# Raw fp32 expert weights on column groups of TensorE, in place of high and low parts

## The chip, the cores, the metric

The kernel runs on one core of one Trainium2 chip. The metric is device time in microseconds, from the first instruction to the end of the program. Lower is better.

## What is computed

One layer of a diffusion trunk for two groups of tokens, 128 prompt tokens and 512 sample tokens of width 1024: a mixing part (convolution, attention, Fourier mixing, gates, output projection), and then a mixture of 16 experts, all in fp32. Only the experts matter here:

```python
cap = CAPACITY_FACTOR * S // N_EXPERTS            # 64 of 512 sample tokens, 16 of 128 prompt tokens
gate, idx = lax.top_k(aff.transpose(0, 2, 1), cap)
xs = jax.vmap(lambda hb, ib: hb[ib])(h, idx)
gg = jnp.einsum('becd,edf->becf', xs, p['w_e_gate'])
uu = jnp.einsum('becd,edf->becf', xs, p['w_e_up'])
y = jnp.einsum('becf,efd->becd', jax.nn.silu(gg) * uu, p['w_e_down']) * gate[..., None]
```

Each expert has three weights of 1024 x 1024 fp32, 4 MB each. Its 80 rows (64 sample, 16 prompt) are added back to the tokens at their indices, and a last RMS norm follows.

## The kernel before

Every engine has its own program, written out by hand, and semaphores order them. Up to about 670 us run the mixing part and its weights; then VectorE picks the tokens of all experts; from 702 us on the experts follow one after the other.

An expert is cut into 12 units of 1 MB of weights (`EXPERT_UNITS`, lines 105 to 115): four for gate, four for up, four for down, interleaved so that one half of the 1024 hidden columns is done before the other. SP loads unit k of each expert into the buffer `w2[k]` (line 490); there are 12 buffers, and it waits until the low part of the same unit of the expert before has been made (`e_lo`, line 480). A gate or up unit is 512 rows by 512 columns, so its pieces in memory are 2 KB long; a down unit is 256 full rows, 4 KB pieces.

TensorE multiplies in the format fp32r, which keeps fewer bits than fp32. So every operand is split: ScalarE casts a unit to its high part (`e_hi_unit`, line 957), VectorE subtracts to get the low part (`e_lo_unit`, line 1505), and `mm3` (lines 1595 to 1597) makes three passes: high by high, high by low, low by high. The halves `h2r` and `l2r` have three buffers each. The tokens and the hidden rows are split the same way (`x_hi`, `x_lo`, `h_hi`, `h_lo`). The stationary operand is 128 x 80 (all 80 rows of the expert), the moving one 128 x 512 of the weights, so an expert takes 12 x 12 = 144 passes.

Around them: POOL gathers the 80 tokens of the next expert into `xe` (line 605) once this expert's have been transposed; TensorE transposes them in eight pieces (`turn_tokens`, line 2065) between units 9 and 10 of the expert before; ScalarE applies SiLU (line 1033), VectorE multiplies gate by up (`gated`, line 1519), TensorE transposes the hidden rows (`turn_h`, line 2098), and after the down units VectorE weights the result (line 1561) and POOL adds it to the tokens in DRAM with a scatter (line 619), one expert at a time. After the last expert, the tokens are read back, and the final norm is made on ScalarE (squares), POOL (root) and VectorE (line 1529), for the last expert's rows last (lines 1583 to 1588).

Two other places in the kernel already multiply raw fp32: line 1651 (the modulation, 32 stationary columns, a matmul for each of four column groups of the array, 256 columns wide) and line 1942 (128 x 128 by 512). In the trace each raw fp32 matmul is two records.

Of the kernel before, what the change touches and what calls it, by code (L numbers as in the profile page):

```python
# [14 lines left out]
F32 = mybir.dt.float32  # L15
# [6 lines left out]
P = 128  # L22
D = 1024
# [74 lines left out]
def freed(n):  # L98
# [11 lines left out]
def expert_unit(k):  # L110

    name, ch, r = EXPERT_UNITS[k]
    if ch is None:
        return name, slice(256 * r, 256 * r + 256), slice(0, D)
    return name, slice(512 * r, 512 * r + 512), slice(512 * ch, 512 * ch + 512)
# [41 lines left out]
def trunk(nc, a, outs, consts, scratch):  # L157
# [23 lines left out]
    with ExitStack() as ctx:  # L181
# [21 lines left out]
        gateT = place(ctx, "gateT", [M_E, E_N])  # L203
# [104 lines left out]
        with ExitStack() as p2:  # L308
            w2_r = place(p2, "w2_r", [P, 2, UN])
            h2r_a = place(p2, "h2r_a", [P, 2, UN], F32R)  # L310
            w2_a = place(p2, "w2_a", [P, 7, UN])
            h2r_b = place(p2, "h2r_b", [P, UN], F32R)
            l2r_a = place(p2, "l2r_a", [P, UN], F32R)
            xe = place(p2, "xe", [M_E, D])
            l2r_b = place(p2, "l2r_b", [P, 2, UN], F32R)
            w2_b = place(p2, "w2_b", [P, 3, UN])
            xTh = place(p2, "xTh", [P, DC, M_E], F32R)
            xTl = place(p2, "xTl", [P, DC, M_E], F32R)
            sg = place(p2, "sg", [M_E, D])
            hTh2 = place(p2, "hTh2", [P, DC, M_E], F32R)  # L320
            hTl2 = place(p2, "hTl2", [P, DC, M_E], F32R)
            ye = place(p2, "ye", [M_E, D])
            g2r = place(p2, "g2r", [M_E, D])
        fin = w2_a[:, 2:5, :].rearrange("p k (j d) -> p (k j) d", j=2)
        xq = fin[0:M_E, TT, :]
        fjunk = w2_a[:, 5, 0:D]
        FIN_ORDER = [1, 2, 3, 4, 0]
        FIN_FREE = 5
# [46 lines left out]
        e_hi = sem("e_hi"); e_lo = sem("e_lo"); e_unit = sem("e_unit")  # L375
        e_col = sem("e_col"); e_x = sem("e_x"); e_xt = sem("e_xt"); e_xh = sem("e_xh"); e_xl = sem("e_xl")
        e_sg = sem("e_sg"); e_h = sem("e_h"); e_ht = sem("e_ht"); e_hh = sem("e_hh"); e_hl = sem("e_hl")
# [23 lines left out]
        w2 = [w2_r[:, SLOT[U_OF[("out", 2)]], :], w2_r[:, SLOT[U_OF[("out", 3)]], :]] + [w2_a[:, i, :] for i in (2, 3, 4, 5, 6, 0, 1)]  # L401
        w2 += [w2_b[:, i, :] for i in range(3)]
        h2r = [h2r_a[:, 0, :], h2r_a[:, 1, :], h2r_b[:, :]]
        l2r = [l2r_a[:, :], l2r_b[:, 0, :], l2r_b[:, 1, :]]
# [35 lines left out]
        def _(sp):  # L440
# [34 lines left out]
            def expert(e):  # L475
                for k in range(12):
                    name, rows, cols = expert_unit(k)
                    src = a[name][0, at(e), rows, cols].rearrange("o (c p) n -> p (o c) n", p=P)
                    if not (isinstance(e, int) and e == 0):
                        sp.wait_ge(e_lo, 12 * e + (k - 11))  # L480
                    elif k < 2:
                        lo_ready(sp, U_OF[("out", 2 + k)])
                    elif k == 2:
                        unit_used(sp, N_U - 1)
                    elif k == 9:
                        sp.wait_ge(s_hst[3], 16)
                        sp.wait_ge(s_xst, 16 * TT)
                        sp.wait_ge(s_t2, 2 * TT)
                        sp.wait_ge(s_hx, 2)
                    sp.dma_start(w2[k].rearrange("p (c n) -> p c n", n=src.shape[2]), src).then_inc(e_w[k], 16)  # L490

            expert(0)
            with sp.Fori(1, E_N) as e:
                expert(e)

            sp.wait_ge(e_lo, 12 * (E_N - 1) + FIN_FREE)
# [10 lines left out]
        def _(gp):  # L507
# [99 lines left out]
            gather(0)  # L607

            def expert(e, last):
                if not last:  # L610
                    gp.wait_ge(e_xt, 2 * e + 2)
                    gather(e + 1)
# [4 lines left out]
                gp.wait_ge(e_y, 2 * e + 2)  # L617
                step()
                gp.indirect_dma_start(acc_d, bass.IndirectOffsetOnAxis(idx_s[:, 0:1], 0), ye[:, :], None,
                                      compute_op=ALU.add).then_inc(e_add, 16)  # L620

            gp.wait_ge(s_xst, 16 * TT)
            expert(0, False)
            with gp.Fori(1, E_N - 1) as e:
                expert(e, False)
# [3 lines left out]
            gp.wait_ge(e_lo, 12 * (E_N - 1) + FIN_FREE)  # L629
# [31 lines left out]
        def _(act):  # L661
# [291 lines left out]
            def e_hi_unit(e, k):  # L953
                act.wait_ge(e_w[k], 16 * e + 16)
                if not (isinstance(e, int) and e == 0 and k < 3):
                    act.wait_ge(e_unit, 12 * e + (k - 2))
                act.copy(h2r[k % 3], w2[k]).then_inc(e_hi, 1)  # L957

# [54 lines left out]
            e_hi_unit(0, 0)  # L1013
            store_h(4)
            for k in (1, 2):
                e_hi_unit(0, k)
            act.dma_start(fgbc, a["final_norm_g"].rearrange("(o d) -> o d", o=1).to_broadcast([P, D])).then_inc(s_fg, 16)
            act.dma_start(g2r[0:CAP_S, :], mods_d[1:2, 3 * D:4 * D].to_broadcast([CAP_S, D])).then_inc(s_g2, 16)
            act.dma_start(g2r[CAP_S:M_E, :], mods_d[0:1, 3 * D:4 * D].to_broadcast([CAP_P, D])).then_inc(s_g2, 16)

            def x_hi(n):

                for hf in range(2):
                    act.wait_ge(e_xt, 2 * n + (hf + 1))
                    act.copy(xTh[:, 4 * hf:4 * hf + 4, :],
                             bank[6 + hf][:, 0:4 * M_E].rearrange("p (c t) -> p c t", c=4)).then_inc(e_xh, 1)

            def silu(e, hf):

                act.wait_ge(e_unit, 12 * e + (4 * hf + 2))  # L1030
                if not (isinstance(e, int) and e == 0) and hf == 0:
                    act.wait_ge(e_ht, 2 * e)
                act.activation(sg[:, 512 * hf:512 * hf + 512], bank[hf][0:M_E, :], ACT.Silu).then_inc(e_sg, 1)

            def h_hi(e, hf):

                act.wait_ge(e_ht, 2 * e + (hf + 1))
                act.copy(hTh2[:, 4 * hf:4 * hf + 4, :],
                         bank[hf][:, 0:4 * M_E].rearrange("p (c t) -> p c t", c=4)).then_inc(e_hh, 1)

            def final_square(i):
                t = FIN_ORDER[i]
                act.wait_ge(e_lo, 12 * (E_N - 1) + FIN_FREE + 1)
# [5 lines left out]
            def expert(e, last):  # L1049
                e_hi_unit(e, 4)  # L1050
                silu(e, 0)
                for k in (5, 6, 7):
                    e_hi_unit(e, k)
                h_hi(e, 0)
                e_hi_unit(e, 8)
                silu(e, 1)
                e_hi_unit(e, 9)
                if last:
                    final_square(0)
                e_hi_unit(e, 10)  # L1060
                if last:
                    final_square(1)
                h_hi(e, 1)
                e_hi_unit(e, 11)
                if not last:
                    e_hi_unit(e + 1, 0)
                    x_hi(e + 1)
                    for k in (1, 2, 3):
                        e_hi_unit(e + 1, k)

            x_hi(0)
            e_hi_unit(0, 3)
# [6 lines left out]
            for i in range(2, TT):  # L1079
                final_square(i)  # L1080
            for hf in range(2):
                act.wait_ge(e_y, 2 * E_N + 1 + hf)
# [8 lines left out]
        def _(dve):  # L1091
# [396 lines left out]
            link(dve.tensor_copy(gateT[0:CAP_S, :], val_b))  # L1488
            dve.tensor_tensor(pick_a, val_a, gateT[0:CAP_S, :], ALU.is_ge)
# [5 lines left out]
            dve.tensor_tensor(gateT[0:CAP_S, :], gateT[0:CAP_S, :], val_a, ALU.max)  # L1495
            dve.tensor_copy(gateT[CAP_S:M_E, :], bank[2][CAP_S:M_E, E_N:2 * E_N])
# [6 lines left out]
            def e_lo_unit(e, k):  # L1503
                dve.wait_ge(e_hi, 12 * e + (k + 1))
                dve.tensor_tensor(l2r[k % 3], w2[k], h2r[k % 3].bitcast(F32),  # L1505
                                  ALU.subtract).then_inc(e_lo, 1)

            def x_lo(e):
                for hf in range(2):
                    dve.wait_ge(e_xh, 2 * e + (hf + 1))  # L1510
                    dve.tensor_tensor(xTl[:, 4 * hf:4 * hf + 4, :], bank[6 + hf][:, 0:4 * M_E].rearrange("p (c t) -> p c t", c=4),  # L1511
# [664 lines left out]
```

## Time and profile before

| | |
|---|---|
| median of 3 runs | 1271.66 us (1271.61 to 1273.93) |
| profiled execution | 1271.71 us |
| its span, first to last instruction | 1269.9 us |
| granted TensorE clock, mean | 0.974 |
| TensorE busy (matmuls) | 1193.8 us, 94% |
| VectorE, ScalarE, POOL busy | 907.7, 612.9, 299.0 us |
| moved by DMA | 301.32 MB |

The page of the profile gives busy times, a strip of 40 slices over the span, the DMA queues, the chain of work that ended last, and the costliest groups of instructions. A matmul's record is longer than the time it holds the array, since it includes the way through it; so the distance from one start to the next is what it costs. PEld are the weight loads of TensorE, which overlap with its matmuls. A clock of 1.00 is 2.4 GHz, 0.50 is 1.2 GHz. Shapes such as 128*80 128x512 read: 128 rows and 80 columns held in the array, 128 x 512 moved through it. "x16" merges records of one line that follow each other.

### The profile page before, as it was taken

The page shows a single profiled execution, that of the slowest core. Times are in us where ns is not written, and L with a number is a line of the kernel's source. Part 1 is how long each engine was busy: PE and PEld are TensorE (multiplying, and loading weights), DVE is VectorE, ACT ScalarE, POOL GpSimd, SP SyncE. Part 2 cuts the span into 40 slices and gives each one's busy share as a digit, 9 for nine tenths or more (in the row PEclk, how much of TensorE's full clock was granted, in tenths as well). Part 3 has the DMA queues.
Part 4 walks back from the last instruction along what each step waited for, and adds up shares of the span by engine and source line. Part 5 has one row for each costly group of instructions (what it writes and reads, how often), then busy time and mean ns, then how long its engine had stood idle before and what let it go on. Part 6 is the DMA issues. An engine that isn't in the chain of part 4 may idle for free.

```text
span 1269.9 us, 18889 instructions
## 1 busy us (share of the span) xinstructions
PE 1193.8 (94%) x7359; PEld 968.2 (76%) x7359; DVE 907.7 (71%) x1029; ACT 612.9 (48%) x688; POOL 299.0 (24%) x204
## 2 busy tenths in 40 slices
PE   4899999999999999999993899999999999999995
PEld 3688799989988999999992566666666666666663
DVE  3599656457765326227557599999999999999996
ACT  3321231224442224123113577777777777777774
POOL 1041001004432223323203022221112222222224
PEclk9899999999999899999996899999999999999998
DMA  9875528231112112254339999999999999999985
GB/s 322 281 209 169 183 67 199 67 107 40 64 34 67 34 67 67 70 180 150 102 117 335 378 346 382 390 381 381 381 381 379 379 379 379 381 381 381 381 321 179
DMA packets 156522, 301.32 MB, mean 237 GB/s; under 512 B 7059, under 2 KB 61335, under 8 KB 156466
## 3 DMA queue, kind: packets, MB, share of 16 engines
q1 hardware_dynamic: 145894, 271.23, 59.7%
q0 software_dynamic: 3872, 12.78, 4.6%
q10 hardware_dynamic: 6700, 16.51, 3.6%
q8 instruction: 42, 0.69, 0.2%
q14 instruction: 14, 0.11, 0.0%
HBM read 285.41 MB, written 15.08 MB: 237 GB/s over the span
## 4 chain that ended last, share of the span: by engine, by line
PE 87%; DVE 6%; DMA 3%; issue 1%; ACT 1%; POOL 0%; SPq 0%; ACTq 0%; POOLq 0%; DVEq 0%
PE bank L1595 17%; PE bank L1596 16%; PE bank L1597 16%; PE bank L1619 5%; PE bank L1621 5%; PE bank L1622 5%; PE bank L1620 5%; PE bank L1624 5%; PE bank L1623 5%; DMA wring<-in_w_ada 2%; DVE fa L1120 2%; PE bank L1882 2%; PE bank L1935 1%; PE bank L2065 1%; PE bank L1867 1%
## 5 line engine op out<-in xcount | busy, mean ns | idle before, releaser
L1595 PE MATMUL bank<-h2r_a,xTh 128*80 128x512 f32 x384 | 152.3, 397 | 1.0 <-DVE xTl L1511 1.0
L597 POOL TENSOR_TENSOR half<-half 1x1 f32<-1x1 f32 x33 | 69.8, 2114 | 348.1 <-DVE ye L1561 345.2
L957 ACT CAST h2r_a<-w_a 128x2048 fp32r<-128x2048 f32 x64 | 122.5, 1914 | 57.6 <-PE bank L1597 57.6
L1597 PE MATMUL bank<-h2r_a,xTl 128*80 128x512 f32 x384 | 150.3, 391 | 0.0
L526 POOL TENSOR_TENSOR lring<-wring,hring 128x2048 fp32r<-128x2048 f32 x20 | 95.3, 4763 | 170.4 <-ACT hring L668 170.4
L1596 PE MATMUL bank<-l2r_b,xTh 128*80 128x512 f32 x320 | 125.7, 393 | 0.0
L1505 DVE TENSOR_TENSOR l2r_b<-w_a,h2r_b 128x2048 fp32r<-128x2048 f32 x48 | 110.3, 2299 | 17.8 <-ACT h2r_b L957 17.8
L1120 DVE SCALAR_TENSOR_TENSOR fa<-fa,cwT 128x655 f32<-128x655 f32 x120 | 121.7, 1045 | 1.4
L1619 PE MATMUL bank<-hTh,hring 128*128 128x320 f32 x320 | 105.4, 329 | 2.7 <-ACT xg_f L674 1.6
L957 ACT CAST h2r_b<-w_a 128x2048 fp32r<-128x2048 f32 x48 | 91.8, 1913 | 31.9 <-PE bank L1597 31.9
L1620 PE MATMUL bank<-hTh,hring 128*128 128x320 f32 x320 | 100.1, 313 | 0.0
L1621 PE MATMUL bank<-hTl,hring 128*128 128x320 f32 x320 | 100.1, 313 | 0.0
L1622 PE MATMUL bank<-hTl,hring 128*128 128x320 f32 x320 | 100.0, 312 | 0.0
L1623 PE MATMUL bank<-hTh,lring 128*128 128x320 f32 x320 | 99.9, 312 | 0.0
L1624 PE MATMUL bank<-hTh,lring 128*128 128x320 f32 x320 | 99.7, 312 | 0.0
L668 ACT CAST hring<-wring 128x2048 fp32r<-128x2048 f32 (+1 forms) x29 | 54.8, 1890 | 77.5 <-PE bank L1624 52.3
L1595 PEld LDWEIGHTS bank<-h2r_a,xTh 128*80 128x80 f32 x384 | 57.1, 149 | 33.4 <-DVE xTl L1511 1.3
L1597 PEld LDWEIGHTS bank<-h2r_a,xTl 128*80 128x80 f32 x384 | 57.3, 149 | 32.5 <-issue 0.7
L1505 DVE TENSOR_TENSOR l2r_a<-w_a,h2r_a 128x2048 fp32r<-128x2048 f32 x32 | 72.9, 2277 | 7.3 <-ACT h2r_a L957 7.3
L1505 DVE TENSOR_TENSOR l2r_b<-w_a,h2r_a 128x2048 fp32r<-128x2048 f32 x32 | 73.2, 2287 | 6.7 <-ACT h2r_a L957 6.7
L1596 PE MATMUL bank<-l2r_a,xTh 128*80 128x512 f32 x192 | 76.4, 398 | 0.0
L1596 PE MATMUL bank<-l2r_b,hTh 128*80 128x512 f32 x192 | 75.3, 392 | 0.0
(363 smaller groups left out, 3127.3 us busy)
## 6 DMA issues: line engine op xcount, KB each, us to landing
w_a<-in_w_e_up SPq DMA_DIRECT2D x64, 1024.0 KB, 13.6
w_b<-in_w_e_down SPq DMA_DIRECT2D x48, 1024.0 KB, 13.1
w_r<-in_w_e_gate SPq DMA_DIRECT2D x32, 1024.0 KB, 11.8
w_a<-in_w_e_gate SPq DMA_DIRECT2D x32, 1024.0 KB, 13.6
wring<-in_w_in SPq DMA_DIRECT2D x20, 1024.0 KB, 5.2
w_a<-in_w_e_down SPq DMA_DIRECT2D x16, 1024.0 KB, 13.7
fa<-in_w_ada SPq DMA_DIRECT2D x14, 1024.0 KB, 8.4
wring<-in_w_ada SPq DMA_DIRECT2D x10, 1024.0 KB, 12.0
```

The costliest lines, as they stand in the source:

```text
L957: act.copy(h2r[k % 3], w2[k]).then_inc(e_hi, 1)
L1120: ins = dve.scalar_tensor_tensor(Y[:, c, :], U[:, c, k:k + Y_N], cwT[:, c, k:k + 1], Y[:, c, :], ALU.mult, ALU.add)
L1505: dve.tensor_tensor(l2r[k % 3], w2[k], h2r[k % 3].bitcast(F32), ALU.subtract).then_inc(e_lo, 1)
L1595: pe.matmul(out, lh, rh, start=start, stop=False)
L1596: pe.matmul(out, lh, rl, start=False, stop=False)
L1597: return pe.matmul(out, ll, rh, start=False, stop=stop)
L1619: pe.matmul(b0, a_h, xh[:, c, t0], start=st, stop=False)
L1620: pe.matmul(b1, a_h, xh[:, c, t1], start=st, stop=False)
L1621: pe.matmul(b0, a_h, xl[:, c, t0], start=False, stop=False)
L1622: pe.matmul(b1, a_h, xl[:, c, t1], start=False, stop=False)
L1623: pe.matmul(b0, a_l, xh[:, c, t0], start=False, stop=en)
L1624: last = pe.matmul(b1, a_l, xh[:, c, t1], start=False, stop=en)
```

## The change

- The experts' weights are multiplied as raw fp32, as they land. The casts and subtractions of weights, tokens and hidden rows are gone, with their buffers.
- All units are 256 full rows (4 KB pieces): q = 1, 0, 2, 3 for gate, then for up, then 0 to 3 for down.
- The array is used in column groups. The 64 sample rows are the stationary operand on two groups of 64 columns, each with its own 512 weight columns; the prompt rows, padded from 16 to 32, on four groups of 32 columns, each with its own 256 weight columns. Per 128 rows of a unit that is 2 matmuls of 512 and 4 of 256 columns. In a unit both sample chunks come first, then both prompt chunks.
- Results lie in PSUM by group, so SiLU, product and weighting work on 128 partitions (samples) and 4 x 16 (prompt); the weighting has 6 instructions instead of 2, the hidden rows are turned in 6 transposes of 128 columns.
- The next expert's first gate unit runs ahead of this expert's down units, one half before and one half after the transposes of the hidden rows. The token transposes move to between units 5 and 6.
- A weight buffer is released when its matmuls are done (`e_unit`). The gather of tokens runs two experts ahead.
- The squares and scalings of the final norm come before the last weighting on VectorE.

```diff
-EXPERT_UNITS = [("w_e_gate", 0, 0), ("w_e_gate", 0, 1), ("w_e_up", 0, 0), ("w_e_up", 0, 1),
-                ("w_e_gate", 1, 0), ("w_e_gate", 1, 1), ("w_e_up", 1, 0), ("w_e_up", 1, 1)]
-EXPERT_UNITS += [("w_e_down", None, q) for q in range(4)]
+EXPERT_UNITS = [(name, q) for name in ("w_e_gate", "w_e_up") for q in (1, 0, 2, 3)]
+EXPERT_UNITS += [("w_e_down", q) for q in range(4)]
+M_PAD = CAP_S + 32
+def used(e, k):
+    return 12 * e + (k + (2 if k >= 8 and not (isinstance(e, int) and e == E_N - 1) else 1))
...
+            for k in range(12):
+                if k == 0:
+                    unit_used(sp, U_OF[("conv", 1)])
+                elif k in (2, 3):
+                    lo_ready(sp, U_OF[("out", k)])
+                elif k == 4:
+                    unit_used(sp, N_U - 1)
+                load(0, k)
+            sp.wait_ge(e_unit, 1)
+            load(0, 0, 1)
+            def expert(e, last):
+                for k in range(1, 8):
+                    sp.wait_ge(e_unit, 12 * e + (k - 11))
+                    load(e, k)
+                if not last:
+                    sp.wait_ge(e_unit, 12 * e + (-3))
+                    load(e, 0, 1)
+                for k in range(8, 12):
+                    sp.wait_ge(e_unit, 12 * e + (k - 10))
+                    load(e, k)
...
+            def expert(e):
+                gp.wait_ge(e_xt, 2 * e + 4)
+                gather(e + 2)
+                scatter(e)
...
+            def weighted(e):
+                for g in range(2):
+                    rows = slice(CAP_S * g, CAP_S * g + CAP_S)
+                    dve.scalar_tensor_tensor(ye[0:CAP_S, 512 * g:512 * g + 512], bank[4][rows, :], gate_s[rows, at(e)],
+                                             g2_s[rows, :], ALU.mult, ALU.mult).then_inc(e_y, 1)
+                    for j in (2 * g, 2 * g + 1):
+                        rows = slice(32 * j, 32 * j + CAP_P)
+                        dve.scalar_tensor_tensor(ye[CAP_S:M_E, 256 * j:256 * j + 256], bank[5][rows, 0:256], gate_p[rows, at(e)],
+                                                 g2_p[rows, :], ALU.mult, ALU.mult).then_inc(e_y, 1)
...
+            def product(e, k, weight_s, weight_p, c):
+                name, q = EXPERT_UNITS[k]
+                out_s, out_p = {"w_e_gate": (bank[0], bank[2]), "w_e_up": (bank[1], bank[3]), "w_e_down": (bank[4], bank[5])}[name]
+                w = w2[k].rearrange("p (c n) -> p c n", c=2)[:, c, :]
+                st, en = k % 4 == 0 and c == 0, k % 4 == 3 and c == 1
+                if weight_s is not None:
+                    for g in range(2):
+                        last = pe.matmul(out_s[64 * g:64 * g + 64, :], weight_s, w[:, 512 * g:512 * g + 512], start=st, stop=en)
+                if weight_p is not None:
+                    for g in range(4):
+                        last = pe.matmul(out_p[32 * g:32 * g + 32, 0:256], weight_p, w[:, 256 * g:256 * g + 256], start=st, stop=en)
+                return last
             def gate_up(e, k):
+                pe.wait_ge(e_w[k], 16 * e + 16)
+                for c in range(2):
+                    product(e, k, x_s(k, c), None, c)
+                for c in range(2):
+                    last = product(e, k, None, x_p(k, c), c)
                 last.then_inc(e_unit, 1)
+            def first_gate(e, c):
...
+                last = product(e, 0, x_s(0, c), x_p(0, c), c)
+                if c == 1:
+                    last.then_inc(e_unit, 1)
...
             def expert(e, last):
-                pe.wait_ge(e_xl, 2 * e + 2)
-                for k in range(5):
+                pe.wait_ge(e_xh, 3 * e + 2)
+                gate_up(e, 1)
+                pe.wait_ge(e_xh, 3 * e + 3)
+                for k in range(2, 6):
                     gate_up(e, k)
...
                 if not last:
                     turn_tokens(e + 1)
+                gate_up(e, 6)
+                last_up(e)
+                if not last:
+                    first_gate(e + 1, 0)
+                turn_h(e)
+                if not last:
+                    first_gate(e + 1, 1)
...
+                pe.wait_ge(e_hh, 2 * e + 1)
+                for k in range(8, 12):
+                    down(e, k)
```

(`last_up` is `gate_up` of unit 7 with a semaphore after the sample chunks; `down` has the same order as `gate_up`.)

## Rows read from the trace of the kernel before

**Rows 1.** Busy time by stretch: us and records per engine, clock, DMA share, GB/s

```profile
1000.00:1100.00 100.00, 100.00 (x471) 65.50 (x470) 91.57 (x59) 73.72 (x53) 23.94 (x17) 1.00 1.04 383
```

**Rows 2.** Waits, 740 to 1230: who waited for whom, us in total, times, longest

```profile
ACT h2r_a L957 <- PE bank L1597: 83.4, 115, 0.9
```

**Rows 3.** TensorE's timeline, experts 9 and 10: start, length, what, count

```profile
1009.15 0.72 PE L2065 MATMUL bank<-ident,xe 80*128 80x80 f32 x8
1009.67 0.43 PE L1595 MATMUL bank<-h2r_a,hTh 128*80 128x512 f32 x1
...
1043.35 0.44 PE L2065 MATMUL bank<-ident,xe 80*128 80x80 f32 x4
```

**Rows 4.** Busy time by stretch: 2 KB pieces, 4 KB pieces

```profile
795.00:803.00 8.00, 8.00 (x39) 5.27 (x38) 7.54 (x5) 5.66 (x5) 0.00 (x0) 1.00 1.04 381
805.00:813.00 8.00, 8.00 (x36) 5.17 (x35) 7.16 (x6) 5.59 (x5) 0.00 (x0) 1.00 1.02 410
```

**Rows 5.** Groups by line, 740 to 1230: busy us, mean ns, idle before

```profile
L957 ACT CAST h2r_a<-w_a 128x2048 fp32r<-128x2048 f32 x58 | 111.0, 1914 | 48.3 <-PE bank L1597 48.3
...
L1519 DVE TENSOR_TENSOR sg<-sg,bank 80x512 f32<-80x512 f32 x28 | 18.9, 674 | 0.0
...
L1038 ACT CAST hTh<-bank 128x320 fp32r<-128x320 f32 x28 | 11.8, 421 | 16.0 <-PE bank L2098 16.0
```

**Rows 6.** TensorE's timeline: a raw fp32 product of 512 columns, full width

```profile
437.47 1.02 PE L1942 MATMUL bank<-fa,ones 128*128 128x512 f32 x2
438.33 0.38 PE L1943 MATMUL bank<-fa,ones 128*128 128x128 f32 x2
```

**Rows 7.** TensorE's timeline: raw fp32 on four column groups

```profile
72.42 0.31 PE L1624 MATMUL bank<-hTh,lring 128*128 128x320 f32 x1
72.66 1.07 PE L1651 MATMUL bank<-fa 128*32 128x256 f32 x16
73.55 0.59 PE L1660 MATMUL bank<-fa 128*2 128x256 f32 x2
74.07 0.41 PE L1619 MATMUL bank<-hTh,hring 128*128 128x320 f32 x1
74.32 0.31 PE L1620 MATMUL bank<-hTh,hring 128*128 128x320 f32 x1
```

**Rows 8.** TensorE's timeline: 128 rows to 64 rows

```profile
304.68 0.39 PE L1882 MATMUL bank<-fa,pT 128*128 128x64 f32 x2
304.99 0.70 PE L1857 MATMUL bank<-fa 64*128 64x256 f32 x4
```

**Rows 9.** TensorE's timeline: transposes of 128 columns

```profile
307.71 0.82 PE L1867 MATMUL bank<-ident,sp 128*128 128x128 f32 x6
308.36 0.27 PE L1890 MATMUL bank<-ident,o 128*128 128x128 f32 x1
```

**Rows 10.** Timeline of the start of expert 0, and landing times of xe

```profile
693.94 1.07 POOL L605 DMA_INDIRECT xe<-scratch_h,idx_g  x1 [0.26 <-issue]
...
702.19 1.33 PE L2065 MATMUL bank<-ident,xe 80*128 80x80 f32 x8 [10.37 <-DMA xe<-scratch_h,idx_g]
...
704.56 0.71 PE L1595 MATMUL bank<-h2r_a,xTh 128*80 128x512 f32 x1 [1.04 <-DVE xTl L1511]
...
DMA to landing us min/median/max: 6.5/6.7/8.2
```

**Rows 11.** Timeline of the end

```profile
1254.20 1.41 DVE L1561 SCALAR_TENSOR_TENSOR ye<-bank,gateT,g2r 80x512 f32<-80x512 f32 x2 [1.27 <-PE bank L1597]
...
1256.73 3.67 DVE L1529 SCALAR_TENSOR_TENSOR w_a<-w_a,stat,fa 128x1024 f32<-128x1024 f32 x3
...
1257.86 2.59 POOL L643 TENSOR_TENSOR stat<-stat 80x1 f32<-80x1 f32 x1 [3.34 <-ACT w_a L1084]
...
1260.54 0.19 POOL L645 TENSOR_SCALAR stat<-stat 80x1 f32<-80x1 f32 x1
```

**Rows 12.** Busy time by stretch: in a fall of the clock

```profile
47.00:54.00 7.00, 5.30 (x22) 5.24 (x23) 6.53 (x14) 1.85 (x3) 0.00 (x0) 0.52 1.09 350
```

More of the change, by code:

```diff
@@ L473, in _, with load @@
                 unit(u)
[L475 to L496, printed above, removed]
+            def load(e, k, ahead=0):
+                name, q = EXPERT_UNITS[k]
+                src = a[name][0, ahead:][at(e), 256 * q:256 * q + 256, :].rearrange("o (c p) n -> p (o c) n", p=P)
+                sp.dma_start(w2[k].rearrange("p (c n) -> p c n", c=2), src).then_inc(e_w[k], 16)
+            for k in range(12):
[18 more added lines that the diff above has]
+                    load(e, k)
+            with sp.Fori(1, E_N - 1) as e:
+                expert(e, False)
+            expert(E_N - 1, True)
+            sp.wait_ge(e_unit, used(E_N - 1, FIN_USED))
             sp.wait_ge(e_add, 16 * (E_N - 1))
@@ L605, in gather, with scatter @@
                 gp.indirect_dma_start(xe[:, :], None, h2_d, bass.IndirectOffsetOnAxis(idx_g[:, 0:1], 0)).then_inc(e_x, 16)
[L607 to L612, printed above, removed]
+            def scatter(e):
                 if not (isinstance(e, int) and e == 0):
@@ L620, in expert @@
                                       compute_op=ALU.add).then_inc(e_add, 16)
+            def expert(e):
+                gp.wait_ge(e_xt, 2 * e + 4)
+                gather(e + 2)
+                scatter(e)
+            gather(0)
+            gp.wait_ge(e_xt, 2)
+            gather(1)
             gp.wait_ge(s_xst, 16 * TT)
-            expert(0, False)
-            with gp.Fori(1, E_N - 1) as e:
-                expert(e, False)
+            expert(0)
+            with gp.Fori(1, E_N - 2) as e:
+                expert(e)
+            scatter(E_N - 2)
             gp.wait_ge(e_add, 16 * (E_N - 1))
@@ new lines, in silu, with hidden @@
+            def silu(e):
+                act.wait_ge(e_unit, used(e, 3))
+                if not (isinstance(e, int) and e == 0):
+                    act.wait_ge(e_ht, 2 * e)
+                act.activation(sg[:, 0:512], bank[0][:, :], ACT.Silu).then_inc(e_sg, 1)
+                act.activation(sg[:, 512:768], bank[2][:, 0:256], ACT.Silu).then_inc(e_sg, 1)
+            def hidden(e):
+                act.wait_ge(e_ht, 2 * e + 1)
+                act.copy(hT_s[:, :, :, :].rearrange("p s g t -> p (s g t)"), bank[1][:, :]).then_inc(e_hh, 1)
+                act.wait_ge(e_ht, 2 * e + 2)
+                act.copy(hT_p[:, :, :, :].rearrange("p s g t -> p (s g t)"), bank[3][:, 0:256]).then_inc(e_hh, 1)
@@ new lines, in last_up @@
+            def last_up(e):
+                pe.wait_ge(e_w[7], 16 * e + 16)
+                product(e, 7, x_s(7, 0), None, 0)
+                product(e, 7, x_s(7, 1), None, 1).then_inc(e_up, 1)
+                product(e, 7, None, x_p(7, 0), 0)
+                product(e, 7, None, x_p(7, 1), 1).then_inc(e_unit, 1)
+            def first_gate(e, c):
+                if c == 0:
+                    if not (isinstance(e, int) and e == 0):
+                        pe.wait_ge(e_sg, 2 * e)
+                    pe.wait_ge(e_w[0], 16 * e + 16)
+                    pe.wait_ge(e_xh, 3 * e + 1)
+                last = product(e, 0, x_s(0, c), x_p(0, c), c)
+                if c == 1:
+                    last.then_inc(e_unit, 1)
@@ L2081, in down @@
             def down(e, k):
[L2083 to L2086 removed]
+                q = EXPERT_UNITS[k][1]
+                pe.wait_ge(e_w[k], 16 * e + 16)
                 for c in range(2):
[L2088 to L2091 removed]
@@ new lines, in down, with turn_h @@
+                for c in range(2):
+                    fc = 2 * q + c
+                    last = product(e, k, None, hT_p[:, fc % 2, fc // 2, :], c)
+                last.then_inc(e_unit, 1)
+            def turn_h(e):
+                for out, n, at_, x in ((bank[1], 4, 0, 1), (bank[3], 2, 512, 2)):
+                    pe.wait_ge(e_h, 2 * e + x)
+                    for c in range(n):
+                        ins = pe.transpose(out[:, c * P:(c + 1) * P], sg[:, at_ + c * P:at_ + (c + 1) * P], ident[:, :])
+                    ins.then_inc(e_ht, 1)
```

253 lines of the change are left out of this document (81 added, 172 removed).

## The prediction

> **What bounds the kernel now.** I read the stretches first. Through the expert stage TensorE is busy in every microsecond at full clock, VectorE 92%, ScalarE 74%, and the 16 DMA engines stand at 1.04, so two resources look full [rows 1]. The waits decide between them: the longest wait of an engine for work on this path is ScalarE's, 83.4 us, for matmuls to free a half buffer; no weight load is waited for, and TensorE waits for nothing [rows 2]. So TensorE sets the pace. Its timeline gives the period: eight token transposes from 1009.15 to 1009.67 (0.065 to 0.07 each), the same again from 1043.35 [rows 3]. One expert costs 34.20 us; less 16 transposes x 0.069 = 1.1, that is 144 passes of 0.230.
>
> The DMA engines are the runner-up. In stretches of 2 KB pieces alone (gate, up) they move 381 GB/s, in 4 KB pieces alone (down) 410 [rows 4]. With a share of 1.04 throughout, DMA needs about the whole 34.2 us per expert today, and only the 12 buffers hide its delays.
>
> **What goes.** 12 casts of 1.91 us on ScalarE [rows 5] and as many subtractions on VectorE per expert. Neither is on the path, so that alone is worth nothing in the loop. Of TensorE, the 144 passes go.
>
> **What comes on TensorE, per expert.** A raw fp32 matmul is two records. Two records of 512 columns take 0.86 us (L1942 at 437.47 to L1943 at 438.33), so 0.429 each [rows 6]. Does work on column groups overlap? L1651 is the same operation as the new prompt product: 32 stationary columns, 256 moving, four groups. Its 16 records start in 0.89 us (72.66 to 73.55) [rows 7]. One after the other they would take 16 x 0.216 = 3.5 us. So the four groups run wholly side by side: four rounds of 0.216 us, two for each set of four matmuls. I take the two groups of 64 to do the same. Then a unit is 4 x 0.429 (samples) + 4 x 0.216 (prompt) = 2.58 us, and 12 units 30.96 us. Were this all, 34.2 would become about 32.2 with transposes.
>
> **The switches.** This is where I think the gain goes. In [rows 7], L1624 needs 320/2.4 = 0.133 us of streaming, yet L1651 starts 0.24 after it: 0.106 us of nothing. Its first round then takes 0.024 longer (0.89 against 4 x 0.216), since the weights cannot be loaded ahead. The way back, L1660 to L1619: two records of 0.213 from 73.55 end at 73.98, L1619 starts 74.07 (0.095 of nothing), and the next one comes 0.25 later for 0.133 of streaming (0.104 more, with a usual 0.014 taken off). The other change of shape looks alike: two records of 64 columns from 304.68, 0.11 in all, and L1857 with 64 rows starts at 304.99, up to 0.15 of nothing after the weight load [rows 8]. An entry thus costs 0.13 us into 32 columns, 0.20 into 128, and for 64 I take the gap of 0.095 plus 0.05, between the loads of 32 and 128 columns. The trace has no change between 64 and 32 columns at full rows; its bounds are nothing and 0.15 plus the load [rows 8]; I take what the nearest rows show [rows 7], 0.10.
>
> The Trainium skill (TensorEngine Tiling (Array Packing), Tiling Modes) lists 128x64 and 128x32 as different modes and says that changing the mode, not the tile, drains the engine. By it each samples-to-prompt change drains; by the reading that only full-array work drains, no price would fall due. The rows on 128 to 32 and back agree with the drain; 64 to 32 no row shows.
>
> The change alternates: every unit is samples, prompt; the first gate unit is samples, prompt, samples, prompt. That is 13 entries into 64 and 13 into 32 columns, plus 2 into full width (token and hidden transposes): 13 x 0.145 + 13 x 0.13 + 2 x 0.20 = 3.98 us. Transposes: 8 x 0.069 + 6 x 0.109 (L1867: six from 307.71 to the next start at 308.36 [rows 9]) = 1.21. Sum: 30.96 + 3.98 + 1.21 = 36.15 us per expert, against 34.20: +1.95, over 16 experts **+31.2 us**.
>
> **The chain through the hidden rows.** From the last up product to the transposes TensorE has the prompt product and half of the next gate unit, 0.99 + 1.0 + 0.56 = 2.5 us; the gating takes 0.68 (L1519) and handovers of some 0.2 each [rows 5], done at 1.0. The copy of 512 columns (0.43 for 320, so 0.65) hides under the other half, 1.57 us. No stall in the loop. In the last expert no gate unit follows, and about 1.7 us show.
>
> **DMA after.** All pieces are now 4 KB: 12.58 MB at 410 GB/s is 30.7 us, plus about 2.3 for gather and scatter (the 34.2 us hold 2.0 beyond 8.39/381 + 4.19/410 = 32.2; I round up, since the queue may lag) gives 33.0 per expert [rows 4]. Below 36.15, and a buffer is released at its matmul, up to 12 units ahead. So loads are hidden. SP has only loads behind each of its waits, in order of release. POOL's gather two experts ahead waits for transposes that TensorE makes after unit 5, and the scatter behind it is due 15 us later. ScalarE's token copies wait for the same transposes and stand ahead of the hidden copies, which come later still: nothing.
>
> **Start.** In expert 0, TensorE waits 10.4 us for the gathered tokens and starts at 702.19, the first product at 704.56 after copy and low part [rows 10]. The low part (0.5 to 1.0 us) goes: -1. The gather landed 8.2 us after its issue, where 6.5 to 6.7 is usual [rows 10]; two of ten weight units now load earlier, and three no longer stand at 688, so I give it -3 (0 to -5). The half clock until about 7 us after the restart stays.
>
> **End.** After the last matmul come ye 1.41, two additions, squares, and POOL's sum of one column, 2.59 us where such an operation takes 0.18 to 0.2, beside three VectorE scalings that wait until then [rows 11]. Those scalings now come earlier: -2.4. The weighting becomes 6 instructions instead of 2: four small ones at about 0.35, +1.4. Together -1.0.
>
> **Sum.** 31.2 - 1 - 3 + 1.7 - 0.2 (expert 15 has no token entry) - 1.0 = +27.7 on the span of 1269.9: 1297.6. The profiled run took 1271.71, 1.8 above its span, and agrees with the median of 1271.66: **1299.5 us**, 2.2% slower.
>
> **Rivals.**
> *Cheap switches.* If a change between 64 and 32 columns costs nothing, the 26 entries between them (3.6 us) go: 36.15 - 3.6 = 32.55, -1.65 per expert: -26 - 3.5 = about 1242 us. DMA at 33.0 for 15 experts (495) still fits into 16 x 32.55 (521). For it: the four groups of L1651 run side by side without loss, so the array serves its parts separately. Against: every change of shape in [rows 7] and [rows 8] shows a gap. Half the price gives 1271: the 26 entries decide the sign at about 0.07 us each. Chance 0.08 for all of it, 0.12 for about half (1247 to 1283), two thirds of it faster.
> *The groups of 64 don't overlap.* 24 chunks x 0.86 more per expert is +20.6, x 16 = +330: about 1630. Against: [rows 7]. Chance 0.03.
> The Trainium skill (TensorE: Matmul & The Clock Gate, Part 3) gives 2.38 times for three column groups, not 3. As a mechanism here that would stretch 30.96 to 39 us, about 1430; [rows 7] show four groups at four times, so it shares that 0.03.
> *The clock.* TensorE falls from an unbroken stream to 31 + 1.2 of 36 us. From 47 to 54 us, with 5.3 of 7 us busy, the clock was 0.52 [rows 12]; each such fall would cost 3 us. At 90% busy I don't expect it: 0.04, 1310 to 1400.
> *It binds as forecast*: 0.73, 1283 to 1318, whose upper end is 0.15 us for each gap.
>
> The range reaches into the half-price case: 1262 to 1318. A measurement tells about 0.2% (2.5 us) from no change. Faster 0.08 + 0.08 = 0.16; same 0.02; slower 0.73 + 0.04 + 0.03 + 0.02 = 0.82, the 0.02 being the rest of the half price.
>
> **What would show it.** Token transposes 36.1 us apart (32.5 if switches are free); in a unit, 1.72 us of samples records, a gap near 0.1, 0.89 of prompt records, a gap; the 64-wide records in pairs within 0.01 us; no wait for e_w loads, landing times that don't grow; the first product near 700.6; POOL's last sum near 0.2 us. I am wrong if the gap from prompt to samples is under 0.07 us, if pairs of 64 are 0.43 apart, or if TensorE waits for weights.

## The result, and the profile after

| | before | changed kernel |
|---|---|---|
| median | 1272.8 us (1271.61 to 1274.04, 4 runs) | 1303.4 us (1302.26 to 1304.37, 4 runs) |
| ratio | 1 | 1.0241, 95% interval 1.0227 to 1.0255 |
| span of the profiled execution | 1269.9 us | 1302.6 us |
| TensorE / VectorE / ScalarE, 1000 to 1100 | 100 / 92 / 74% | 100 / 14 / 8% |
| period of an expert | 34.20 us | 36.22 us |

The change costs 2.4%. 1299.5 us was predicted, with a range of 1262 to 1318; on the span +27.7 us was predicted. The profiled execution is the longest of its four (1304.37 us), so its span stands 32.7 us above that of before, while the medians stand 30.6 apart.

The busy times of the stretch that [rows 1] show for before (us and records of TensorE, its weight loads, VectorE, ScalarE and POOL, then clock, DMA share, GB/s), and the waits between 740 and 1230 us, longest first:

```profile
1000.00:1100.00 100.00, 100.00 (x838) 32.98 (x834) 13.61 (x24) 7.64 (x21) 9.45 (x18) 1.00 1.01 365
```

```profile
POOL half L598 <- DVE ye L1514: 321.8, 14, 23.0
ACT sg L1032 <- PE bank L2042: 291.2, 14, 20.8
DVE ye L1510 <- PE bank L2042: 212.7, 14, 15.2
DVE sg L1501 <- PE bank L2039: 207.9, 13, 16.2
```

VectorE and ScalarE now wait nearly all the time for TensorE, and TensorE waits for nobody. It was the bound and still is, so the 24 casts and subtractions per expert were taken off two engines that set no pace.

TensorE's timeline of the changed kernel (start, length, line, what, records). Two starts of the token transposes (L2027) give the period: 1014.70 to 1050.92, 36.22 us. Below them two units; L2039 is the sample product (64 stationary columns), L2042 the prompt product (32):

```profile
1014.70 0.77 PE L2027 MATMUL bank<-ident,xe 80*128 80x80 f32 x8
1050.92 0.77 PE L2027 MATMUL bank<-ident,xe 80*128 80x80 f32 x8
```

```profile
1003.22 1.94 PE L2039 MATMUL bank<-w_m,xT 128*64 128x512 f32 x8
1005.09 1.07 PE L2042 MATMUL bank<-w_m,xT 128*32 128x256 f32 x16
1006.09 1.94 PE L2039 MATMUL bank<-w_m,xT 128*64 128x512 f32 x8
1007.96 1.07 PE L2042 MATMUL bank<-w_m,xT 128*32 128x256 f32 x16
```

Read the starts, not the lengths: from samples to prompt 1.87 us, where 4 x 0.429 = 1.72 is streaming; from prompt to samples 1.00, where 4 x 0.216 = 0.86 is streaming. So 0.15 and 0.14 us of each stretch are spent on the change of width, 0.29 per unit. The columns themselves run side by side as forecast: eight records of 512 columns in 1.72 us are two at a time, 16 of 256 in 0.86 are four at a time.

### The profile page after: what moved, and what is told of

It reads as the page before. It is cut to its first block, busy times and chain, and to the rows that moved or that the text cites. A ratio compares the mean times of both kernels' runs of the same rounds, so it can differ in the third digit from the quotient of the medians.

```text
span 1302.6 us, 22735 instructions
## 1 busy us (share of the span) xinstructions
PE 1226.8 (94%) x9631; PEld 801.0 (61%) x9631; DVE 481.1 (37%) x842; ACT 250.4 (19%) x512; POOL 220.0 (17%) x204
## 4 chain that ended last, share of the span: by engine, by line
PE 88%; DVE 5%; DMA 3%; issue 1%; POOL 1%; ACT 1%; SPq 0%; ACTq 0%; POOLq 0%; DVEq 0%
PE bank L2039 28%; PE bank L2042 15%; PE bank L1581 5%; PE bank L1582 5%; PE bank L1583 5%; PE bank L1586 5%; PE bank L1585 5%; PE bank L1584 5%; PE bank L1557 3%; PE bank L1559 3%; PE bank L1558 3%; DMA wring<-in_w_ada 2%; DVE fa L1112 2%; PE bank L1844 1%; PE bank L2094 1%
## 5 line engine op out<-in xcount | busy, mean ns | idle before, releaser
L2039 PE MATMUL bank<-w_m,xT 128*64 128x512 f32 x768 | 186.0, 605 | 0.0
L2039 PE MATMUL bank<-w_m,hT_s 128*64 128x512 f32 x512 | 124.0, 605 | 0.3 <-issue 0.3
L1510 DVE SCALAR_TENSOR_TENSOR ye<-bank,gate_s,g_s 64x512 f32<-64x512 f32 x32 | 24.0, 749 | 228.5 <-PE bank L2042 227.9
L2042 PE MATMUL bank<-w_m,xT 128*32 128x256 f32 x1536 | 102.8, 385 | 0.0
L2039 PEld LDWEIGHTS bank<-w_m,xT 128*64 128x64 f32 x768 | 46.6, 136 | 89.4 <-issue 88.2
L2042 PEld LDWEIGHTS bank<-w_m,xT 128*32 128x32 f32 x1536 | 40.1, 109 | 94.4 <-issue 77.9
L2039 PEld LDWEIGHTS bank<-w_m,hT_s 128*64 128x64 f32 x512 | 31.1, 136 | 62.9 <-issue 62.9
L2042 PE MATMUL bank<-w_m,hT_p 128*32 128x256 f32 x1024 | 68.5, 385 | 0.0
L2039 PE MATMUL bank<-w_c,xT 128*64 128x512 f32 x256 | 66.6, 620 | 0.0
L1581 PEld LDWEIGHTS bank<-hTh,hring 128*128 128x128 f32 x320 | 61.6, 193 | 8.1 <-issue 4.6
L598 POOL TENSOR_TENSOR half<-half 1x1 f32<-1x1 f32 x33 | 6.0, 183 | 353.8 <-DVE ye L1514 349.3
```

The source lines that it names most:

```text
L1581: pe.matmul(b0, a_h, xh[:, c, t0], start=st, stop=False)
L2039: last = pe.matmul(out_s[64 * g:64 * g + 64, :], weight_s, w[:, 512 * g:512 * g + 512], start=st, stop=en)
L2042: last = pe.matmul(out_p[32 * g:32 * g + 32, 0:256], weight_p, w[:, 256 * g:256 * g + 256], start=st, stop=en)
```

## The experiments

**How the period depends on the number of changes of width.** The first four runs leave the streaming time as it is and only change the order, or the width, of the products. I count an entry each time that TensorE goes over to 64 or to 32 stationary columns, from the other width or from the transposes; the changed kernel has 26 per expert.

*alternate*: every second unit has its prompt product first, so that two stretches of one width meet.

```diff
+                for prompt in ((True, False) if k in (2, 4, 6) else (False, True)):
+                    for c in range(2):
+                        last = product(e, k, None, x_p(k, c), c) if prompt else product(e, k, x_s(k, c), None, c)
...
-                last = product(e, 0, x_s(0, c), x_p(0, c), c)
+                product(e, 0, None, x_p(0, c), c)
+                last = product(e, 0, x_s(0, c), None, c)
...
+                for prompt in ((True, False) if k in (9, 11) else (False, True)):
```

> The changed kernel with every second unit in the order prompt, samples (units 2, 4, 6, 9, 11 and both halves of the first gate unit), so that the tile width changes 15 times per expert instead of 26; nothing else differs. Theory of the switches (0.14 us each, from the changed kernel's trace: 0.136 from prompt to samples, 0.152 from samples to prompt): the period falls from 36.22 by 11 x 0.144 to 34.64 us, the time from 1303.4 to about 1278. Rival, that the surplus over the 31 us of streaming comes from unit boundaries (waits on semaphores, many short instructions): the period stays at 36.2, the time at 1303.

Measured: 1279.71 us (1279.58 to 1281.55), 1.0061 times before (1.0044 to 1.0077).

*grouped*: the sample products of several units together, then their prompt products.

```diff
+                for k in (2, 3):
+                    landed(e, k)
+                    samples(e, k)
+                for k in (1, 2, 3):
+                    prompts(e, k).then_inc(e_unit, 1)
+                for k in range(4, 8):
+                    landed(e, k)
+                    prompts(e, k)
+                if not last:
+                    turn_tokens(e + 1)
+                for k in range(4, 8):
+                    samples(e, k).then_inc(e_unit, 1)
...
+                for k in range(8, 12):
+                    landed(e, k)
+                    prompts(e, k)
+                for k in range(8, 12):
+                    samples(e, k).then_inc(e_unit, 1)
```

> The changed kernel with the samples of several units together and then their prompts: gate S123 P123, up P4567, token transposes, up S4567, next first gate unit S, hidden transposes, P of it, down P then S. 4 changes of width per expert instead of 26. Theory of the switches: 36.22 - 22 x 0.144 = 33.05 us per expert, with up to 0.3 of stall behind the hidden transposes 33.1 to 33.4; about 1256 us, faster than the kernel before. Weights are needed in bursts of four now, and DMA needs some 33.0 us per expert: if it binds, TensorE waits for weights in the trace and the period is 33.5 to 34.2 (1262 to 1272). Rival of unit boundaries: 36.2, 1303.

Measured: 1257.3 us (1255.57 to 1259.04), 0.9881 times before (0.9865 to 0.9898). With the same products and the same operands as the changed kernel, it beats the kernel before by 1.2%.

*one_width*: the prompt product runs on two groups of 64 columns, so nothing changes width but the transposes. Its stationary rows there are the samples' (edits of `x_p` and `down`, not shown), so the kernel leaves out the prompt's expert results.

```diff
-                    for g in range(4):
-                        last = pe.matmul(out_p[32 * g:32 * g + 32, 0:256], weight_p, w[:, 256 * g:256 * g + 256], start=st, stop=en)
+                    for g in range(2):
+                        last = pe.matmul(out_p[64 * g:64 * g + 64, 0:256], weight_p, w[:, 256 * g:256 * g + 256], start=st, stop=en)
```

> The changed kernel with the prompt's product made on two groups of 64 columns, with the samples' stationary rows, 256 moving columns each: same streaming time, no change of width at all except around the transposes. It leaves out the prompt's expert results (half of their columns isn't computed, the rest is of other rows). Theory of the switches: the starts from samples to prompt lie 1.72 us after the first sample record and the period falls to 36.22 - 24 x 0.144 = 32.8 us, about 1249 us, unless weights (33.0 us per expert) are late at the end. Rival, that narrow or grouped matmuls as such have surplus: 35 to 36.2, 1285 to 1303. It has half the prompt records, so a rival of too many instructions would expect the gain here too, but not in the two runs before.

Measured: 1252.02 us (one run).

*by_chunk*: each chunk of 128 rows has its sample and then its prompt product, in all units but the last up unit; the same edit in `down` is not shown.

```diff
                 for c in range(2):
                     product(e, k, x_s(k, c), None, c)
-                for c in range(2):
                     last = product(e, k, None, x_p(k, c), c)
```

> The changed kernel with samples and prompt alternating per chunk of 128 rows, as in the first gate unit: 46 changes of width instead of 26. Theory of the switches: 36.22 + 20 x 0.144 = 39.1 us per expert, about 1350 us. Rival of unit boundaries: 36.2, 1303.

Measured: 1349.34 us (one run).

The token transposes in the timelines of *grouped*, *one_width*, *alternate* and *by_chunk*, in this order, two starts of each:

```profile
1020.20 0.77 PE L2026 MATMUL bank<-ident,xe 80*128 80x80 f32 x8
1053.25 0.77 PE L2026 MATMUL bank<-ident,xe 80*128 80x80 f32 x8
```

```profile
1018.29 0.77 PE L2027 MATMUL bank<-ident,xe 80*128 80x80 f32 x8
1051.06 0.77 PE L2027 MATMUL bank<-ident,xe 80*128 80x80 f32 x8
```

```profile
1001.52 0.77 PE L2027 MATMUL bank<-ident,xe 80*128 80x80 f32 x8
1036.15 0.77 PE L2027 MATMUL bank<-ident,xe 80*128 80x80 f32 x8
```

```profile
998.97 0.77 PE L2027 MATMUL bank<-ident,xe 80*128 80x80 f32 x8
1038.07 0.77 PE L2027 MATMUL bank<-ident,xe 80*128 80x80 f32 x8
```

| kernel | entries per expert | period, us | difference per entry |
|---|---|---|---|
| one_width | 2 | 32.77 | |
| grouped | 4 | 33.05 | 0.14 |
| alternate | 15 | 34.63 | 0.144 |
| changed kernel | 26 | 36.22 | 0.145 |
| by_chunk | 46 | 39.10 | 0.144 |

Five kernels lie on one line with a slope of 0.144 us. The price is thus one of each change and independent of how much work lies between two changes. It isn't that of changing the stationary operand or the result bank: *one_width* changes both as often, only at one width, and there samples and prompt follow each other in exactly their streaming time. Its timeline, 0.86 and 1.72 us from start to start:

```profile
1012.17 1.03 PE L2042 MATMUL bank<-w_m,xT 128*64 128x256 f32 x8
1013.03 1.89 PE L2039 MATMUL bank<-w_m,xT 128*64 128x512 f32 x8
1014.75 1.03 PE L2042 MATMUL bank<-w_m,xT 128*64 128x256 f32 x8
```

The rivals with cheap switches, as a whole and at half the price, fall with this. So does the reading that only full-array work drains. The Trainium skill (TensorEngine Tiling (Array Packing), Tiling Modes), which has a drain for each change of mode and 128x64 and 128x32 as two modes, agrees with the five periods.

**What raw fp32 costs without column groups.** *raw_full* is the kernel before with one raw product in place of the three passes. The casts stay as copies, off the path; the same edit in the down units and the types of the buffers are not shown:

```diff
-                    last = mm3(out, xTh[:, 4 * r + c, :], xTl[:, 4 * r + c, :], wh[:, c, :], wl[:, c, :],
-                               r == 0 and c == 0, r == 1 and c == 3)
+                    last = pe.matmul(out, xTh[:, 4 * r + c, :], wh[:, c, :], start=r == 0 and c == 0, stop=r == 1 and c == 3)
```

> The kernel before with raw fp32 operands in the expert products but no column groups: one full-width matmul of 80 stationary columns and 512 moving ones in place of the three passes of the high and low parts (the casts and subtractions stay as copies of fp32 and no longer matter to the result). It prices the first half of the change alone. Two records of 0.429 us for each 512 columns instead of three passes of 0.23: 48 x 0.86 = 41.2 us and 1.1 of transposes, 42.3 per expert against 34.2, so 1271.7 + 16 x 8.1 = 1402 us. A theory in which a raw fp32 matmul costs no more than the three passes gives 1272 or less.

Measured: 1403.28 us (one run). Two starts of the token transposes in its timeline, 42.32 us apart, and a unit of eight records (four products) that takes 3.43 us, 0.43 per record:

```profile
997.79 0.72 PE L2065 MATMUL bank<-ident,xe 80*128 80x80 f32 x8
1040.11 0.72 PE L2065 MATMUL bank<-ident,xe 80*128 80x80 f32 x8
```

```profile
1012.08 3.60 PE L2077 MATMUL bank<-h2r_b,xTh 128*80 128x512 f32 x8
1015.51 7.03 PE L2077 MATMUL bank<-h2r_a,xTh 128*80 128x512 f32 x16
```

So the change is two changes. Raw fp32 alone makes the kernel 130 us slower; the column groups, with the rest of the change, give back 100 of it as they are written, and 146 where the products are grouped by width.

**The start.** *held* puts off the last four loads of expert 0:

```diff
                 elif k == 4:
                     unit_used(sp, N_U - 1)
+                elif k == 8:
+                    sp.wait_ge(e_x, 16)
                 load(0, k)
```

> The changed kernel, but in expert 0 the four loads of the down matrix (4 MB) are issued only when the first gather of tokens has landed, instead of being queued from 674.93 us on with the four of the up matrix. Theory that the queue delays the start: with the transfers of weights drained by some 685 us, the stores of the hidden rows land sooner than 7.3 us after the last one is computed and the gather lands in 6.5 us or less instead of 8.1; the first product comes 2 to 5 us sooner (701 to 704 on a run like the profiled one), loop unchanged at 36.22 per expert, 1299 to 1301 us. Rival, that the gather's 8 us are its own length whatever is queued: first product where it was, 1303 us. Second rival, that the loads put off come back as waits for weights in experts 0 and 1: 1305 to 1310 us, with waits of TensorE for e_w in the trace.

Measured: 1298.97 us (1297.9 to 1300.77), 1.0208 times before (1.0191 to 1.0225). The start in the changed kernel (the index copy, the gather's issue, the first transposes, the first product), then in *held*, where the lines stand two further down:

```profile
695.68 0.18 POOL L601 COPY idx_g<-idxT 80x1 uint32<-80x1 uint32 x1 [7.30 <-DMA scratch_h<-fa]
696.51 1.08 POOL L606 DMA_INDIRECT xe<-scratch_h,idx_g  x1 [0.39 <-issue]
704.61 1.33 PE L2027 MATMUL bank<-ident,xe 80*128 80x80 f32 x8 [11.18 <-DMA xe<-scratch_h,idx_g]
705.88 1.97 PE L2039 MATMUL bank<-w_c,xT 128*64 128x512 f32 x4
```

```profile
694.33 0.18 POOL L603 COPY idx_g<-idxT 80x1 uint32<-80x1 uint32 x1 [6.48 <-DVE idxT L1488]
694.95 1.08 POOL L608 DMA_INDIRECT xe<-scratch_h,idx_g  x1 [0.18 <-issue]
698.88 1.33 PE L2029 MATMUL bank<-ident,xe 80*128 80x80 f32 x8 [5.98 <-DMA xe<-scratch_h,idx_g]
700.15 1.97 PE L2041 MATMUL bank<-w_c,xT 128*64 128x512 f32 x4
```

With no weights queued the gather takes 3.9 us from issue to landing, not 8.1, and POOL waits for the indices (DVE), no longer for the store of the last hidden rows (DMA scratch_h). The first product comes 5.7 us sooner: 4.2 by the gather, 1.0 by the store, and 0.5 since VectorE has the indices sooner in this execution, which is not the edit's. The medians stand 4.4 us apart. The DMA share between the gather's issue and its landing is 0.95 in the changed kernel and 0.29 in *held*. The loads that were put off caused no wait of TensorE.

*grouped_held* has both edits, of *grouped* and of *held*.

> Products grouped by width, as in the run called grouped (1257.3 us), and in expert 0 the loads of the down matrix put off until the first gather has landed. If the queue delays the start: 2 to 5 us less than grouped, 1252 to 1255 us. If the gather has its own length: 1257. Here the loop has little slack for the transfers (period 33.04 us against my 33.0 for DMA), and units are freed in batches, so a lag of 4 MB (10 us) could show as waits for weights: then 1258 to 1265 us.

Measured: **1251.62 us** (1249.3 to 1253.06), 0.9839 times before (0.9822 to 0.9855). The gains add up: this is the fastest version, 1.6% below the kernel before and 4.0% below the change as it was made. TensorE's waits from 690 us on contain none for a weight load:

```profile
PE bank L2015 <- DVE fa L1475: 12.9, 1, 12.9
PE bank L2028 <- DMA xe<-scratch_h,idx_g: 6.1, 1, 6.1
PE bank L2081 <- DVE sg L1503: 0.9, 1, 0.9
PE bank L2043 <- issue: 0.8, 1, 0.8
```

**How near the DMA is.** In *grouped* the median landing time of an up unit grows from 12.2 us (740 to 870) to 17.9 (1100 to 1230), though nothing waits. *thin_prompt* takes work from TensorE until the transfers must show; it leaves out most of the prompt's product:

```diff
+                        n = 256 if st or en else 32
-                        last = pe.matmul(out_p[32 * g:32 * g + 32, 0:256], weight_p, w[:, 256 * g:256 * g + 256], start=st, stop=en)
+                        last = pe.matmul(out_p[32 * g:32 * g + 32, 0:n], weight_p, w[:, 256 * g:256 * g + n], start=st, stop=en)
```

> The changed kernel with the prompt product cut to 32 of the 256 moving columns of each group, but for the first and last chunk of a result; this leaves out 7/8 of the prompt rows' results, and TensorE needs some 29 us per expert, less than any estimate of the DMA. It shows the DMA's own need. In the run called grouped the landing time of a weight unit grows from about 12 us (740 to 870) to 17.7 (1100 to 1230), 0.54 per expert at a period of 33.04; in one_width by 0.74 at 32.77. Both say that DMA needs 33.5 to 33.6 us per expert (13.2 MB at 393 GB/s is 33.6) and that 12 buffers hid it for 16 experts. Expected by this: TensorE waits for weights in each expert, the period of the token transposes is 33.6, about 1230 us. By the prediction's DMA term of 33.0 the period is 33.0 and the time 1221. If the DMA keeps less than 29 us, no waits and about 1190.

Measured: 1248.78 us (one run). Three things in its trace. First the stretches (columns as above): DMA is full and TensorE no longer is. It now waits for weights, longest and most for an up unit.

```profile
1000.00:1100.00 100.00, 89.89 (x902) 30.53 (x890) 13.49 (x24) 7.64 (x21) 9.44 (x18) 1.00 1.03 395
```

```profile
PE bank L2039 <- DMA w_m<-in_w_e_up: 16.1, 14, 1.8
```

Then the token transposes:

```profile
838.58 0.77 PE L2027 MATMUL bank<-ident,xe 80*128 80x80 f32 x8
868.14 0.77 PE L2027 MATMUL bank<-ident,xe 80*128 80x80 f32 x8
902.71 0.49 PE L2027 MATMUL bank<-ident,xe 80*128 80x80 f32 x4
936.06 0.77 PE L2027 MATMUL bank<-ident,xe 80*128 80x80 f32 x8
970.01 0.77 PE L2027 MATMUL bank<-ident,xe 80*128 80x80 f32 x8
1003.68 0.50 PE L2027 MATMUL bank<-ident,xe 80*128 80x80 f32 x4
```

Up to 868 an expert takes 29.6 us, TensorE's own pace; from 902.71 to 1003.68 it takes 33.66. That is the DMA's need, 33.6 as expected, and no longer 33.0. The loads that were ahead in 12 buffers lasted for some six experts.

The time of 1248.8 instead of 1230 is a miss of mine, and the third thing. Ten of the 18.8 us are the tail: the last product's last record starts at 1220.86, and from there it is 26 us to the end, not 16. The rest lies before; the part of it that I can name is that DMA was not full while TensorE started (share 0.39 from 704 to 712). ScalarE's first square and VectorE's timeline at the end:

```profile
1220.00 1.06 ACT L1048 ACTIVATE w_m<-w_m 128x1024 f32<-128x1024 f32 x1 [8.73 <-DMA w_m<-scratch_acc]
1230.18 1.28 DVE L1520 SCALAR_TENSOR_TENSOR w_m<-w_m,stat,fa 128x1024 f32<-128x1024 f32 x1 [0.71 <-POOL stat L643]
1231.38 0.73 DVE L1510 SCALAR_TENSOR_TENSOR ye<-bank,gate_s,g_s 64x512 f32<-64x512 f32 x1
```

The scalings of the final norm (L1520), which the change put ahead of the last weighting (L1510), end at 1231.4, ten us after the last product, and the weighting stands behind them. They follow the squares, and the squares wait until 1220.0 for the tokens to be read back. A part of the change that costs nothing in the changed kernel thus becomes the bound as soon as the experts end sooner. It starts to show in the other fast versions: from the last record's start to the end it is 16.1 us in the changed kernel, 16.7 in *grouped_held*, 18.5 in *one_width*.

## Why the prediction held, step by step

| term | predicted | measured |
|---|---|---|
| from the first product to the last, 16 experts | +31.2 +1.7 -0.2 = +32.7 | +31.4 (549.2 to 580.6) |
| start, up to the first product | -4 | +1.3 (704.56 to 705.88) |
| tail after the last matmul | -1.0 | 0.0 (16.1 in both) |
| sum on the span | +27.7 | +32.7 |

The forecast came out 5.0 us low on the span: 5.3 by the start and 1.0 by the tail, less 1.3 in the experts.

**The loop: right, in its parts as well.** 36.15 us per expert was predicted and 36.22 measured. Streaming is 12 x 2.58 = 30.96 by the starts in *one_width*. A pair of entries costs 0.288 where [rows 7] had given 0.275, 13 pairs +0.17 us. The two sets of transposes with their entries took 0.70 and 0.81 us, 1.51 where 1.61 was predicted (an entry into 128 columns costs 0.15, not 0.20). The price of a change between 64 and 32 columns at full rows, which no row of before showed, was taken from 32 to 128 and back and proved to be the same to 5%. That step decided the sign: at 0.07 us per entry the changed kernel would have drawn level.

The periods alone give 16 x 2.02 = 32.3 us, and with the last expert's 0.57 (below) and -0.2 one would expect 32.7, not the 31.4 measured. Some 0.7 of the difference is the clock, by my estimate: in both traces TensorE is back at 1.00 at about 709.4 us, so the changed kernel, which starts 1.3 us later, spends less of its first unit at 0.50. The last 0.6 us I can't place.

**The last expert's stall: right in kind, three times too large.** The end of its gate and up units:

```profile
1273.16 0.69 DVE L1501 TENSOR_TENSOR sg<-sg,bank 128x512 f32<-128x512 f32 x1 [15.35 <-PE bank L2039]
1273.97 1.12 PE L2094 MATMUL bank<-ident,sg 128*128 128x128 f32 x6
...
1274.66 0.59 ACT L1038 COPY hT_s<-bank 128x512 f32<-128x512 f32 x1 [11.16 <-PE bank L2094]
1275.15 0.38 ACT L1040 COPY hT_p<-bank 128x256 f32<-128x256 f32 x1
1275.35 1.94 PE L2039 MATMUL bank<-w_m,hT_s 128*64 128x512 f32 x8 [0.25 <-issue]
```

From the transposes to the down product are 1.38 us, 0.57 more than the 0.81 in the loop. I had added up handovers and copy in full. Of the six transposes (`x6`) the last two start at 1274.65. The samples' copy starts at 1274.66, beside these two, so part of it runs under work that the period contains already.

**The start: the step that failed.** I gave the gather -3 us because more units would load earlier and three would no longer stand at 688. They do load earlier, but that brings nothing: SP (which issues the loads) sends off the last eight units between 672.64 and 682.9 in one go, and the DMA engines are full until 703 (a share of 1.02 from 702 to 703, 0.12 from 704 to 705). So the gather, issued at 696.51, lands only at 704.6, after 8.1 us, as in [rows 10]. *held* shows that the queue is the cause. The three units at 688 had a use that I overlooked: SP of the kernel before held them until all but the last of the hidden rows were stored, and issued them behind the last store (686.81).

```profile
688.65 1.53 SPq L490 DMA_DIRECT2D w_b<-in_w_e_down x3
```

In the changed kernel all weights go ahead of the last store (688.41), POOL waits for it to land, and the gather is issued 2.07 us after VectorE's first cast of indices, where it was 1.12. The missing low part did bring its share, 2.37 us from the first transposes to the first product before, 1.27 after. Together: from that cast (692.82 before, 694.44 after) to the first product are 11.7 us before and 11.4 after, -0.3 where -4 was predicted. The rest of the +1.3 is not the change's. The code ahead of 670 us is the same, and TensorE, busy throughout in both, had a granted clock of 0.66 between 454 and 464 us in this execution and 0.83 in that of before. Between the same two activations of ScalarE around that stretch lie 13.06 us before (452.89 to 465.95) and 14.60 after (452.97 to 467.57), which is nearly all of the 1.6 us by which the cast comes later. In the profiled kernels that cast comes between 692.5 and 694.7 us, in no order that follows the changes.

```profile
454.00:464.00 10.00, 10.00 (x55) 10.00 (x56) 5.06 (x5) 1.52 (x1) 5.72 (x2) 0.66 0.01 2
```

```profile
454.00:464.00 10.00, 10.00 (x66) 10.00 (x66) 5.32 (x6) 1.44 (x1) 5.78 (x2) 0.83 0.01 2
```

(Above the changed kernel, below it before.)

**The tail: the gain came and was spent again.** The weighting and the sum of one column in the changed kernel:

```profile
1286.96 0.74 DVE L1510 SCALAR_TENSOR_TENSOR ye<-bank,gate_s,g_s 64x512 f32<-64x512 f32 x1
1287.74 0.98 DVE L1514 SCALAR_TENSOR_TENSOR ye<-bank,gate_p,g_p 16x256 f32<-16x256 f32 x2
...
1292.91 0.19 POOL L648 TENSOR_TENSOR stat<-stat 80x1 f32<-80x1 f32 x1 [7.34 <-ACT w_m L1076]
```

POOL's sum fell from 2.59 us [rows 11] to 0.19, as predicted. But from the first weighting to the first square (1291.30) are now 4.34 us, before 2.04 (1254.20 to 1256.24), +2.3 where +1.4 was predicted: a small weighting, 16 x 256, takes 0.5 us and not the 0.35 for which the prediction had no row.

**DMA: hidden as predicted, its need 0.7 us too low.** TensorE waited for no weights. The need of 33.0 us per expert was worked out from the two rates in [rows 4] and a remainder, and measures 33.66 in *thin_prompt*. At a period of 36.22 that made no difference. It matters for the rival of free switches: at 32.55 the loop would presumably have run on the units loaded ahead, as *one_width* does at 32.77 and *grouped* at 33.05.

**The clock and the overlap.** From 712 us to the end of the last expert the granted clock was 1.00 (2.4 GHz), although TensorE streams only 31 of 36 us. Two groups of 64 and four of 32 columns overlap wholly. They reach 2 and 4 times one group. The 2.38 times that the Trainium skill (TensorE: Matmul & The Clock Gate, Part 3) gives is for three groups; no run here had three, so that figure is not tested.

## What to carry to other kernels

Count the changes of stationary width before putting products of different width side by side on the array, and price each at 0.14 us: here the same products were 2.4% slower or 1.2% faster than before by their order alone. When a wait is dropped, look at what else it held back: here weight loads that had stood behind the last store of the hidden rows went ahead of it, and a full queue of weights kept the first gather at 8.1 us where 3.9 was possible. Once a loop is near the next bound, take work away from the first one in an experiment and read the second bound directly, and read the tail too, since work that is hidden behind the loop comes out there.

## What the runs showed of the hardware

- A change between 64 and 32 stationary columns, both at 128 rows, costs 0.144 us on average of both directions, as a change to 128 columns does (0.15, from the two stretches of transposes); a change of operand or result bank at one width costs nothing.
- Raw fp32 at 512 columns takes 0.43 us per record and two records per product, at full width as on groups. On groups, two products of 64 columns or four of 32 columns take the time of one.
- An indirect gather of 80 rows of 4 KB lands after 3.9 us with no weights queued (a share of 0.29) and after 8.1 to 8.2 behind a full queue of weights.
- With 4 KB pieces and the gathers and scatters of an expert, the DMA engines at a share of 1.03 move 391 to 395 GB/s over long stretches; 410 is the rate of weights alone [rows 4].
